# A hybrid attention and DeltaNet decoder block on eight cores: first loads and rope table of the next sequence moved into the feed-forward, GpSimd's zeroing of QK cut into pieces

## The chip, the cores and the metric

The kernel runs on 8 cores of one Trainium2 chip. Each core computes two of 16 sequences, one after the other, with no exchange between cores. The metric is the device time of the slowest core in microseconds (us); lower is better.

## The reference, cut to what matters

One decoder layer with two groups of heads side by side, then a SwiGLU feed-forward and a final norm:

```
h = rmsnorm(x, norm1_g);  proj = h @ w_in
q, k_cmp, k_slc, k_win = partial_rope(..., positions)      # first 16 of 64 columns of each head are turned
o_nsa = gates * (compressed + selected + window attention) # 8 heads, 2 key groups
o_gdn = gated DeltaNet of silu(conv(qkv))                  # 4 heads of 128, chunks of 64
x = x + concat(rmsnorm(o_nsa), gated_rmsnorm(o_gdn)) @ w_out
x = x + (silu(h2 @ w_gate) * (h2 @ w_up)) @ w_down         # h2 = rmsnorm(x, norm2_g)
out = rmsnorm(x, final_g)
```

x is 16 x 2048 x 1024 float32, d_ff is 2816. Rope's angle is position times eight fixed frequencies, so its sine and cosine depend on `positions` alone.

## The kernel before, in words

Every engine has a program written out by hand (`pe_program`, `act_program`, `dve_program`, `pool_program`, `sp_program`, lines 1697 to 1768). Instructions of one engine run in written order; between engines there are semaphores, kept by the class `Sig`: `up` names an event, `wait_ge` waits for it. For each sequence s the stages are: proj, gproj, mix (attention and recurrence interleaved), out, ffn. After each, `barrier` (line 390) makes every engine wait for the last event of all others; SyncE's last events include the landing of the output stores.

**Projection of the attention half** (`pe_proj`, `act_proj`, `dve_proj`, `sp_norm`). The sequence has 16 tiles of 128 tokens. For a tile, SyncE loads x into one of three buffers `n_xt` (line 456; from the fourth tile on, once the norm of the tile three before has read it). ScalarE squares and sums it and makes 1/rms by Ln and Exp (`act_norm`). VectorE scales it to bfloat16 `n_hn` (`dve_normed`, line 503). TensorE transposes it (line 527), and VectorE writes `hT` with the gain (`dve_transposed`). TensorE multiplies hT with the weights `wqk` (16 matmuls of 512 columns) and `wtm` (8 of 288). ScalarE copies the result to `tok`, VectorE turns the rope columns into `tok` (line 718), TensorE transposes tok, and both copy the transposed heads from PSUM into `QK` and `KV` (lines 646 and 694). VectorE's order in a tile: hT of the next tile, the normed tile after that, rope, a small copy `graw`, the copies of the tile before.

Ahead of the first tile, VectorE computes rope's angles (`dve_norm`, line 472: a cast, products, reduction to half a turn) and ScalarE their sine into `tab` (line 513). It needs the position (`posi`) and the constants of `sp_consts_first`: the 776 KB table `cbf` (identity, masks), frequencies and gain. All engines wait for these through `first_in`.

**GpSimd in this stage** (`pool_load_proj`, `pool_proj`, lines 532 to 571) issues the weight loads (`wqk`, `wtm`, `w1` and `w2` of the compression, four gate-side weights `gwb`), then fills small tiles with constants (`Vtok`'s ones, `kcT`, `vca`, `selb`, `hid`), and last it zeroes partitions 64 to 95 of QK, 32 x 16384 elements (line 569) and 32 x 4096 (line 570). These rows carry the selection mask's part of keys and queries; the slots 8 and 9 get a selector table from DRAM (`esel`, line 467) instead. In sequence 0, ten more loads of constants follow `esel` on SyncE's queue, ahead of the load of the fourth tile.

**Feed-forward** (`pool_ffn`, `pe_ffn`, `act_ffn`, `dve_ffn`, `sp_ffn`, lines 1600 to 1694). Two halves of 1024 tokens; in each, 22 chunks of 128 columns of gate and up, two token blocks for each chunk, written as `actT`, then eight tiles of the down projection, the residual and the final norm (`fin`). TensorE uses six PSUM banks in turn, so that it comes back to a bank three products later. GpSimd loads the gate and up weights three chunks ahead, SyncE loads the residual `x2` and stores the output.

**Memory.** Arenas lay tiles over one another by stage. Before, the projection's weights, x buffers and tables lie on space that the feed-forward uses for `wd` and `actT`, so nothing of the next sequence can be loaded until the barrier behind the feed-forward.

Of the kernel before, what the change touches and what calls it, by code (L numbers as in the profile page):

```python
# [158 lines left out]
def build_program(tables, learning):  # L159
# [109 lines left out]
    tab = al("tab", [128, 2, NT, 16], F32)  # L269
    KV0 = al.at  # L270
# [9 lines left out]
    wqk = al("wqk", [128, 2, 8, 512], BF16)  # L280
    wtm = al("wtm", [128, 8, NTM], BF16)
# [13 lines left out]

    n_xt = [al(f"n_xt{i}", [128, D], F32) for i in range(3)]
    al = Arena(XB0, "n")
    n_junk = al("junk", [128, D], BF16)
    n_stat = al("stat", [128, NT, 2], F32)
    posi = al("posi", [128, NT], I32)  # L300
    posf = al("posf", [128, NT], F32)
    assert al.at <= AC0
    al = Arena(AC0, "n")
    n_hn = [al(f"hn{i}", [128, D], BF16) for i in range(2)]
    angi = al("angi", [128, 2, NT, 16], I32)
    ang = al("ang", [128, 2, NT, 16], F32)
# [52 lines left out]
    al = Arena(V0, "f")  # L359
    actT = al("actT", [128, NFC, 1024], BF16)  # L360
# [171 lines left out]
    def pool_load_proj(e, s):  # L532
# [24 lines left out]
    def pool_proj(e, s):  # L557
# [8 lines left out]
        for i in range(4):  # L566
            e.memset(hid[i][:], 0.0).then_inc(*p_pool.up(("cmp0", s)))
# [1324 lines left out]
```

## Time and profile before

| | us |
|---|---|
| median of 3 runs (2678.36 to 2774.76) | 2678.4 |
| the profiled execution | 2677.95 |
| its span on the slowest core (core 1) | 2676.4 |
| spans of the eight cores | 2658.3 to 2676.4 |
| TensorE busy | 2279.4 (85%) |
| VectorE busy | 1427.0 (53%) |
| ScalarE busy | 1315.7 (49%) |
| GpSimd busy | 673.2 (25%) |
| mean granted clock of TensorE, core 1 | 0.940 |

The span runs from the first to the last instruction on one core. The engines are called PE (TensorE), DVE (VectorE), ACT (ScalarE), POOL (GpSimd) and SP (SyncE) in the rows. An idle time in brackets stands ahead of an instruction, with what ended it. POOLq and SPq are the queues that issue transfers. In names of tiles, `s_gn_xt` is n_xt, `s_nhn` is n_hn, `s_nang` rope's angles, `s_f...` tiles of the feed-forward. Line numbers are those of the kernel before.

### The profile page before, as it was taken

The numbers are of one execution on the slowest core, as the hardware profiler recorded it, in microseconds if no ns is written. First come the engines' busy times: TensorE is split into PE (matmuls) and PEld (weight loads), VectorE is DVE, ScalarE is ACT, GpSimd is POOL, SyncE is SP. The second block draws the span as 40 slices with busy tenths as digits, with TensorE's granted clock in tenths as the row PEclk, the third lists the DMA queues.
The fourth block names the chain that finished last, engine by engine and source line by source line (L and its number), as shares of the span: only waits on it lengthen the run. The fifth ranks groups of instructions, "written<-read, shape, count | busy, mean of one in ns | idle before, by whom it ended". The sixth has DMA issues, their size and how long they took to land.

```text
span 2676.4 us, 53127 instructions; the slowest of 8 cores (2658.3 to 2676.4 us)
## 1 busy us (share of the span) xinstructions
PE 2279.4 (85%) x17716; PEld 1295.3 (48%) x17716; DVE 1427.0 (53%) x2761; ACT 1315.7 (49%) x2751; POOL 673.2 (25%) x943
## 2 busy tenths in 40 slices
PE   3989678787879999999959896777778799999997
PEld 2644356565654444444425443565556544444443
DVE  5758677777656212211267686777676562122122
ACT  3868467777873111211147774677778631112111
POOL 3001135545540120010030111454555402200100
PEclk9989889998999999999979897899989899999999
DMA  7112000000008774352261110000000177734422
GB/s 167 64 17 32 1 6 6 6 6 6 10 6 263 123 116 97 103 79 48 102 163 48 21 29 1 6 6 6 6 6 10 40 256 118 118 87 103 79 55 87
DMA packets 65688, 167.52 MB, mean 63 GB/s; under 512 B 8976, under 2 KB 9104, under 8 KB 64656
## 3 DMA queue, kind: packets, MB, share of 16 engines
q0 software_dynamic: 40176, 77.85, 18.7%
q1 hardware_dynamic: 25248, 86.27, 9.4%
q8 instruction: 151, 2.47, 0.4%
q14 instruction: 113, 0.93, 0.1%
HBM read 208.37 MB, written 33.55 MB: 90 GB/s over the span
## 4 chain that ended last, share of the span: by engine, by line
PE 63%; DVE 15%; issue 9%; ACT 8%; DMA 2%; POOL 2%; DVEq 1%; ACTq 0%; SPq 0%; POOLq 0%
PE ps L400 61%; DVE s_gacc L414 4%; ACT s_PT L403 2%; DMA s_oxt<-x 1%; ACT s_gacc L403 1%; DVE s_sm L406 1%; DVE s_Sst L406 1%; ACT s_gxbuf L403 1%; DVE s_gM L406 1%; DVEq L59 1%; DMA s_gn_xt<-x 1%; DVE s_impsum L406 1%; ACT s_gq L403 1%; DVE s_selb L411 1%; ACT s_gX L403 1%
## 5 line engine op out<-in xcount | busy, mean ns | idle before, releaser
L403 ACT ACTIVATE s_PT<-ps 128x512 bf16<-128x512 f32 (+3 forms) x1152 | 520.7, 507 | 207.0 <-PE ps L400 197.9
L400 PE MATMUL ps<-s_hT,s_fwgu 128*128 128x512 bf16 x2816 | 612.4, 381 | 4.2 <-DVE s_hT L406 4.2
L400 PEld LDWEIGHTS ps<-s_hT,s_fwgu 128*128 128x128 bf16 x2816 | 276.4, 98 | 339.4 <-issue 10.0
L406 DVE TENSOR_TENSOR s_factT<-ps,s_fsgt 128x512 bf16<-128x512 f32 x176 | 121.7, 692 | 486.7 <-PE ps L400 479.3
L400 PE MATMUL ps<-s_QK 96*128 96x512 bf16 (+3 forms) x1088 | 367.7, 349 | 15.3 <-ACT s_PT L403 11.1
L403 ACT ACTIVATE s_fsgt<-ps 128x512 bf16<-128x512 f32 x176 | 105.1, 597 | 485.0 <-PE ps L400 485.0
L400 PE MATMUL ps<-s_Vtok,s_PT 128*128 128x65 bf16 x3296 | 285.7, 198 | 24.4 <-DVE s_onsa L406 18.3
L400 PE MATMUL ps<-s_fwd,s_factT 128*128 128x512 bf16 x1408 | 304.5, 379 | 0.0
L400 PEld LDWEIGHTS ps<-s_Vtok,s_PT 128*128 128x128 bf16 x3296 | 221.0, 101 | 125.4 <-issue 51.6
L414 DVE SCALAR_TENSOR_TENSOR s_gacc<-s_gxbuf,s_convw,s_gacc 128x512 f32<-128x512 f32 x288 | 213.9, 750 | 55.5 <-ACT s_gacc L403 27.8
L400 PE MATMUL ps<-s_hT,s_gwb 128*128 128x512 bf16 x1024 | 238.0, 383 | 6.0 <-DVE s_nbeta L410 6.0
L1510 POOL DMA_DIRECT2D s_fwgu<-wg x88 | 47.0, 534 | 757.9 <-PE ps L400 753.6
L400 PEld LDWEIGHTS ps<-s_fwd,s_factT 128*128 128x128 bf16 x1408 | 137.7, 98 | 166.2
L400 PE MATMUL ps<-s_cbf 128*128 128x128 bf16 (+1 forms) x768 | 188.8, 247 | 0.0
L406 POOL TENSOR_TENSOR s_onsa<-s_onsa,s_tmpo 128x256 f32<-128x256 f32 x128 | 92.7, 724 | 324.7 <-DVE s_tmpo L406 319.5
L403 ACT ACTIVATE s_fjunk<-s_fx3t 128x1024 bf16<-128x1024 f32 x32 | 33.8, 1056 | 254.7 <-DVE s_fx3t L406 254.7
L400 PEld LDWEIGHTS ps<-s_hT,s_gwb 128*128 128x128 bf16 x1024 | 94.8, 98 | 108.6 <-issue 11.2
L400 PEld LDWEIGHTS ps<-s_QK 96*128 96x128 bf16 x1088 | 111.0, 102 | 39.0 <-issue 24.7
L406 DVE TENSOR_TENSOR s_fx3t<-ps,s_fx2t 128x512 f32<-128x512 f32 x64 | 44.2, 691 | 157.5 <-PE ps L400 157.5
L406 DVE TENSOR_TENSOR s_gM<-ps,s_gM 128x512 bf16<-128x512 f32 x160 | 109.5, 684 | 29.1 <-PE ps L400 28.1
L400 PE MATMUL ps<-s_wqk,s_hT 128*128 128x512 bf16 x512 | 121.0, 391 | 0.0
L1192 DVE CAST s_gY<-ps 128x512 bf16<-128x512 f32 x128 | 88.0, 687 | 50.8 <-PE ps L400 49.3
(219 smaller groups left out, 3667.8 us busy)
## 6 DMA issues: line engine op xcount, KB each, us to landing
s_fwgu<-wg POOLq DMA_DIRECT2D x88, 256.0 KB, 4.1
s_fwgu<-wu POOLq DMA_DIRECT2D x88, 256.0 KB, 5.0
s_gn_xt<-x SPq DMA_DIRECT2D x32, 512.0 KB, 4.4
s_oxt<-x SPq DMA_DIRECT2D x32, 512.0 KB, 8.4
x2s<-s_ox2t SPq DMA_DIRECT2D x32, 512.0 KB, 6.3
s_fx2t<-x2s SPq DMA_DIRECT2D x32, 512.0 KB, 4.0
out<-s_fx3t SPq DMA_DIRECT2D x32, 512.0 KB, 2.9
s_fwd<-wd POOLq DMA_DIRECT2D x44, 256.0 KB, 6.3
```

Of the source, the lines that this page charges most:

```text
L59: e.wait_ge(self.sem, v)
L400: return e.matmul(out, lhsT, rhs, start=start, stop=stop, skip_group_check=skip)
L403: return e.activation(out=out, in_=in_, func=func, **kw)
L406: return e.tensor_tensor(out=out, in0=in0, in1=in1, op=op)
L411: return e.tensor_scalar(out=out, in0=in0, scalar1=s1, scalar2=s2, op0=op0, op1=op1)
L414: return e.scalar_tensor_tensor(out=out, in0=in0, scalar=scalar, in1=in1, op0=op0, op1=op1)
L1192: e.tensor_copy(out=Y[i % 2][1 - l % 2][:], in_=v4(rec_bank(f"Y{l}", i))).then_inc(*r_dve.up((f"Y{l}", s, i)))
L1510: e.dma_start(out=wgu[rg][:], in_=wg_d[u % NFC]).then_inc(*wgu_in[rg].up((s, u), 16))
```

## The change

Five things are changed together.

1. Memory: `actT` is split in two (`actTa` on QK's first slots, `actTb`), and x buffers 0 and 1, `wqk`, `wtm`, `gwb`, rope's table, angles and position get space of their own behind the feed-forward's tiles. The third x buffer stays on shared space.
2. The next sequence's first loads go out during the feed-forward: GpSimd issues wqk, wtm and the four gwb behind its last gate and up weights; SyncE issues the position at the stage's start and x0 and x1 ahead of the last store.
3. Rope's table of the next sequence is made in the feed-forward: VectorE's angles ahead of the fifth chunk's products, ScalarE's sine ahead of the seventh chunk.
4. GpSimd's zeroing becomes ten memsets of 32 x 2048, each behind the rope of a tile (tiles 3 to 12). Its constants that need `cbf` wait for `first_in` alone; w1, w2 and, in sequence 0, gwb are issued behind the fourth normed tile.
5. In sequence 0, wqk and wtm are issued at once; the position goes first on SyncE's queue; only 264 KB of cbf are loaded at first; esel and the other constants go out ahead of x8 instead of x3. TensorE's wait for esel moves to the end of the stage.

```diff
-    tab = al("tab", [128, 2, NT, 16], F32)
...
+    n_hn = [al(f"n_hn{i}", [128, D], BF16) for i in range(2)]
+    n_junk = al("n_junk", [128, D], BF16)
+    n_stat = al("n_stat", [128, NT, 2], F32)
+    n_xt2 = al("n_xt2", [128, D], F32)
...
-    actT = al("actT", [128, NFC, 1024], BF16)
+    actT_a = Arena(Q0, "f")("actTa", [128, 8, 1024], BF16)
+    al = Arena(F0, "f")
+    actT_b = al("actTb", [128, NFC - 8, 1024], BF16)
...
+    al = Arena(al.at, "p")
+    n_xt = [al(f"xt{i}", [128, D], F32) for i in range(2)] + [n_xt2]
+    wqk = al("wqk", [128, 2, 8, 512], BF16)
+    wtm = al("wtm", [128, 8, NTM], BF16)
+    GW0 = al.at
+    gwb = [al(f"wb{i}", [128, 1024], BF16) for i in range(4)]
+    tab = al("tab", [128, 2, NT, 16], F32)
...
     def sp_consts_first(e):
-        for out, in_ in ((cbf[:], cbf_d[:]), (ropec[:], ropec_d[:]), (g1T[:], g1_d[:])):
+        for out, in_ in ((ropec[:], ropec_d[:]), (g1T[:], g1_d[:]), (cbf[:, 0:1056], cbf_d[:, 0:1056])):
...
     def sp_norm(e, s):
-        e.dma_start(out=posi[:], in_=pos_d[s]).then_inc(*pos_in.up(s, 16))
-        for i in range(1 if s == 0 else 0, NT):
-            if i == 3:
+        for i in range(2 if s else 1, NT):
+            if i == 8:
...
-    def act_norm(e, s, i):
-        if i == 0:
-            n_dve.wait_ge(e, ("angle", s))
-            act(e, tab[:], ang[:], AF.Sin, scale=6.283185).then_inc(*n_act.up(("tab", s)))
+    def act_rope(e, s):
+        n_dve.wait_ge(e, ("angle", s))
+        act(e, tab[:], ang[:], AF.Sin, scale=6.283185).then_inc(*n_act.up(("tab", s)))
...
+        first_in.wait_ge(e, "all")
+        for g in range(2):
+            e.tensor_copy(out=vca[g][:, 65:97], in_=ovl).then_inc(*p_pool.up(("cmp0", s)))
+
+    def pool_rows(e, s):
+        for n, slot in enumerate((0, 1, 2, 3, 4, 5, 6, 7, 10, 11)):
+            p_dve.wait_ge(e, ("rope", s, n + 3))
+            p_pool.wait_ge(e)
+            e.memset(QK[64:96, slot, :], 0.0).then_inc(*p_pool.up(("rows", s)))
...
         pe_norm(e, s, 0)
-        esel_in.wait_ge(e, s)
...
         const_in.wait_ge(e, "all")
+        esel_in.wait_ge(e, s)
...
-        p_pool.wait_ge(e, ("ones", s))
+        if s == 0:
+            act_rope(e, s)
         act_norm(e, s, 0)
         act_norm(e, s, 1)
+        p_pool.wait_ge(e, ("ones", s))
...
     def pool_ffn(e, s):
...
+        if s + 1 < NSEQ:
+            pool_load_first(e, s + 1)
+            n_act.wait_ge(e, ("tab", s + 1))
+            for w in range(4):
+                pool_load_gwb(e, s + 1, w)
...
     def act_ffn(e, s):
         for th in range(2):
             for fc in range(NFC):
+                if th == 0 and fc == 6 and s + 1 < NSEQ:
+                    act_rope(e, s + 1)
...
     def dve_ffn(e, s):
         for th in range(2):
             for fc in range(NFC):
+                if th == 0 and fc == 4 and s + 1 < NSEQ:
+                    dve_rope(e, s + 1)
...
     def sp_ffn(e, s):
...
+        if s + 1 < NSEQ:
+            sp_load_x(e, s + 1, 0)
+            sp_load_x(e, s + 1, 1)
         store(NT - 1)
...
     def pool_program(e):
-        first_in.wait_ge(e, "all")
         for s in range(NSEQ):
+            if s == 0:
+                pool_load_first(e, s)
+            pool_proj(e, s)
+            n_dve.wait_ge(e, ("hn", s, 3))
             pool_load_proj(e, s)
-            pool_proj(e, s)
+            if s == 0:
+                for w in range(4):
+                    pool_load_gwb(e, s, w)
+            pool_rows(e, s)
```

On GpSimd, from the end of sequence 0's feed-forward into sequence 1 (wqk, wtm and gwb are projection weights, w_99 and w_100 the compression's), before:

```order
L1511 DMA s_fwgu_187<-wu 128x1024
L534 DMA s_wqk<-wqk 128x4096 x2
L535 DMA s_wtm<-wtm 128x2304
L536 DMA s_w_99<-w 128x4096
L537 DMA s_w_100<-w 128x192
L555 DMA s_gwb_102<-wfm 128x1024
L555 DMA s_gwb_103<-wfm 128x1024
L555 DMA s_gwb_104<-wfm 128x1024
L555 DMA s_gwb_105<-wfm 128x1024
L558 MEMSET s_Vtok 128x64
```

and now, with the names s_pwqk, s_pwtm and s_pwb for the same weights:

```order
L1527 DMA s_fwgu_174<-wu 128x1024
L544 DMA s_pwqk<-wqk 128x4096 x2
L545 DMA s_pwtm<-wtm 128x2304
L565 DMA s_pwb_195<-wfm 128x1024
L565 DMA s_pwb_196<-wfm 128x1024
L565 DMA s_pwb_197<-wfm 128x1024
L565 DMA s_pwb_198<-wfm 128x1024
L568 MEMSET s_Vtok 128x64
```

The order is nearly the same; the stage's barrier, which is no row, stood ahead of wqk and stands ahead of Vtok now, and the compression's weights have left this place.

On GpSimd, the zeroing in sequence 1, before:

```order
L567 MEMSET s_hid_92 128x128
L567 MEMSET s_hid_93 128x128
L569 MEMSET s_QK 32x16384
L570 MEMSET s_QK 32x4096
L779 MEMSET s_gxbuf_106 128x3
```

and now:

```order
L576 MEMSET s_hid_92 128x128
L579 COPY s_vca_77<-s_cbf 128x32
L579 COPY s_vca_78<-s_cbf 128x32
L548 DMA s_w_96<-w 128x4096
L549 DMA s_w_97<-w 128x192
L585 MEMSET s_QK 32x2048 x10
L795 MEMSET s_gxbuf_104 128x3
```

Two memsets became ten, each with a wait of its own for a tile's rope, and the compression's weights are issued ahead of them.

On SyncE, from the last output stores of sequence 0 into sequence 1 (s_nposi is the position, s_gn_xt the x buffers), before:

```order
L1691 DMA s_fx2t_198<-x2s 128x1024
L1686 DMA out<-s_fx3t_199 128x1024
L1686 DMA out<-s_fx3t_200 128x1024
L463 DMA s_nposi<-pos 128x16
L460 DMA s_gn_xt_114<-x 128x1024
L460 DMA s_gn_xt_115<-x 128x1024
L460 DMA s_gn_xt_116<-x 128x1024
L467 DMA s_QK<-esel 32x2048 x2
```

and now (s_pxt_191, s_pxt_192 and s_n_xt_103 are the x buffers):

```order
L1718 DMA s_fx2t_186<-x2s 128x1024
L1711 DMA out<-s_fx3t_187 128x1024
L467 DMA s_pxt_191<-x 128x1024
L467 DMA s_pxt_192<-x 128x1024
L1711 DMA out<-s_fx3t_188 128x1024
L467 DMA s_n_xt_103<-x 128x1024
L467 DMA s_pxt_191<-x 128x1024
```

x0 and x1 moved ahead of the last store, and the selector table and the position are gone from here.

## Rows read from the trace of the kernel before

**Rows 1.** The page of the slowest core: its first line.
```profile
span 2676.4 us, 53127 instructions; the slowest of 8 cores (2658.3 to 2676.4 us)
```

**Rows 2.** Timeline of 0 to 40 us: start us, us, engine, line, operation [idle before <-releaser].
```profile
10.09 0.17 DVE L476 CAST s_nposf<-s_nposi 128x16 f32<-128x16 int32 x1 [8.75 <-DMA s_nposi<-pos]
...
10.42 1.22 POOL L534 DMA_DIRECT2D s_wqk<-wqk  x2 [9.73 <-DMA s_g1T<-g]
...
15.44 0.69 DVE L406 TENSOR_TENSOR s_nang<-s_nang,s_tab 128x512 f32<-128x512 f32 x1
...
16.52 1.28 ACT L403 ACT_TABLE_LOAD   x1 [16.52 <-POOL s_kcT L560]
...
18.67 13.74 POOL L569 MEMSET s_QK<- 32x16384 bf16 x1
...
21.82 15.15 DVE L410 TENSOR_SCALAR s_nhn<-s_gn_xt,s_nstat 128x1024 bf16<-128x1024 f32 x2 [5.68 <-ACT s_nstat L403]
...
32.37 4.05 POOL L570 MEMSET s_QK<- 32x4096 bf16 x1
...
36.89 1.20 DVE L406 TENSOR_TENSOR s_hT<-ps,s_g1T 128x1024 bf16<-128x1024 bf16 x1
...
39.05 5.25 PE L400 MATMUL ps<-s_wqk,s_hT 128*128 128x512 bf16 x16
```

**Rows 3.** Timeline of 50 to 56 us, sequence 0, the fourth tile.
```profile
52.35 1.06 ACT L403 ACTIVATE s_njunk<-s_gn_xt 128x1024 bf16<-128x1024 f32 x1 [6.59 <-DMA s_gn_xt<-x]
...
55.26 0.61 PE L527 MATMUL ps<-s_cbf,s_nhn 128*128 128x128 bf16 x8 [4.65 <-DVE s_nhn L410]
```

**Rows 4.** Timeline of TensorE, sequence 0: its last tile's query matmuls.
```profile
126.19 3.62 PE L400 MATMUL ps<-s_wqk,s_hT 128*128 128x512 bf16 x16
```

**Rows 5.** The same tile of sequence 1.
```profile
1454.01 3.62 PE L400 MATMUL ps<-s_wqk,s_hT 128*128 128x512 bf16 x16
```

**Rows 6.** Timeline of 1334 to 1374 us, from one sequence to the next.
```profile
1334.73 1.46 PE L400 MATMUL ps<-s_fwd,s_factT 128*128 128x512 bf16 x6
...
1343.77 1.05 POOL L534 DMA_DIRECT2D s_wqk<-wqk  x2 [102.68 <-DMA out<-s_fx3t]
...
1352.72 13.74 POOL L569 MEMSET s_QK<- 32x16384 bf16 x1
...
1356.98 14.03 DVE L410 TENSOR_SCALAR s_nhn<-s_gn_xt,s_nstat 128x1024 bf16<-128x1024 f32 x2 [5.38 <-ACT s_nstat L403]
...
1373.09 5.53 PE L400 MATMUL ps<-s_wqk,s_hT 128*128 128x512 bf16 x16
```

**Rows 7.** Timeline of 1402 to 1411 us, one tile of sequence 1 in its stride.
```profile
1402.50 1.06 ACT L403 ACTIVATE s_njunk<-s_gn_xt 128x1024 bf16<-128x1024 f32 x1
...
1404.51 0.75 DVE L410 TENSOR_SCALAR s_nhn<-s_gn_xt,s_nstat 128x1024 bf16<-128x1024 f32 x1 [0.67 <-ACT s_nstat L403]
...
1406.29 0.39 DVE L406 TENSOR_TENSOR s_tok<-s_rt,s_rt 128x224 bf16<-128x224 f32 x1
...
1407.94 1.23 DVE L406 TENSOR_TENSOR s_hT<-ps,s_g1T 128x1024 bf16<-128x1024 bf16 x1
...
1409.84 0.75 DVE L410 TENSOR_SCALAR s_nhn<-s_gn_xt,s_nstat 128x1024 bf16<-128x1024 f32 x1 [0.67 <-ACT s_nstat L403]
```

**Rows 8.** A group of VectorE, 200 to 1000 us: xcount | busy us, mean ns | idle before.
```profile
L1108 DVE COPY s_QK<-ps 32x2048 bf16<-32x2048 bf16 x8 | 9.8, 1222 | 8.5 <-PE ps L1018 8.4
```

**Rows 9.** The same for GpSimd over the whole span.
```profile
L406 POOL TENSOR_TENSOR s_gEA<-s_gEb,s_gEA 128x512 f32<-128x512 f32 x32 | 40.5, 1267 | 18.1 <-ACT s_gEb L403 16.3 <-POOL s_gEA L406 0.2
```

**Rows 10.** Page, part 5: VectorE in the feed-forward: xcount | busy us, mean ns | idle before.
```profile
L406 DVE TENSOR_TENSOR s_factT<-ps,s_fsgt 128x512 bf16<-128x512 f32 x176 | 121.7, 692 | 486.7 <-PE ps L400 479.3
```

**Rows 11.** DMA issues of 0 to 160 us: KB each, median us to landing.
```profile
s_gn_xt<-x SPq DMA_DIRECT2D x16, 512.0 KB, 4.4
s_wqk<-wqk POOLq DMA_DIRECT2D x2, 1024.0 KB, 15.9
...
s_negA<-gdnc SPq DMA_DIRECT2D x1, 2.0 KB, 37.0
```

More of the change, by code:

```diff
@@ L284, in build_program @@
     posT = al("posT", [128, 2, 16], BF16)
-    assert al.at <= B0
+    n_hn = [al(f"n_hn{i}", [128, D], BF16) for i in range(2)]
+    n_junk = al("n_junk", [128, D], BF16)
+    n_stat = al("n_stat", [128, NT, 2], F32)
+    n_xt2 = al("n_xt2", [128, D], F32)
+    PROJ_END = al.at
     al = Arena(B0, "g")
-    gwb = [al(f"wb{i}", [128, 1024], BF16) for i in range(4)]
-    XB0 = al.at
     xbuf = [al(f"xbuf{i}", [128, 515], F32) for i in range(2)]
-    AC0 = al.at
     acc = [al(f"acc{i}", [128, 512], F32) for i in range(2)]
@@ L294, in build_program @@
     sqb = [al(f"sqb{i}", [128, 512], BF16) for i in range(2)]
[L296 to L306, printed above, removed]
+    CONV_END = al.at
     al = Arena(B0)
@@ L365, in build_program, with actT @@
     f_stat = al("stat", [128, 8], F32)
+    assert PROJ_END <= al.at
+    al = Arena(al.at, "p")
+    n_xt = [al(f"xt{i}", [128, D], F32) for i in range(2)] + [n_xt2]
+    wqk = al("wqk", [128, 2, 8, 512], BF16)
+    wtm = al("wtm", [128, 8, NTM], BF16)
+    assert CONV_END <= al.at
+    GW0 = al.at
+    gwb = [al(f"wb{i}", [128, 1024], BF16) for i in range(4)]
+    tab = al("tab", [128, 2, NT, 16], F32)
+    al = Arena(GW0, "r")
+    angi = al("angi", [128, 2, NT, 16], I32)
+    ang = al("ang", [128, 2, NT, 16], F32)
+    posi = al("posi", [128, NT], I32)
+    posf = al("posf", [128, NT], F32)
+    def actT(fc):
+        return actT_a[:, fc, :] if fc < 8 else actT_b[:, fc - 8, :]
     n_pe, n_act, n_dve = sig("norm_pe"), sig("norm_act"), sig("norm_dve")
@@ L426, in sp_consts_first @@
     def sp_consts_first(e):
-        for out, in_ in ((cbf[:], cbf_d[:]), (ropec[:], ropec_d[:]), (g1T[:], g1_d[:])):
+        for out, in_ in ((ropec[:], ropec_d[:]), (g1T[:], g1_d[:]), (cbf[:, 0:1056], cbf_d[:, 0:1056])):
             e.dma_start(out=out, in_=in_).then_inc(*first_in.up("all", 16))
     def sp_consts(e):
-        for out, in_ in ((selc[:].rearrange("p a b -> p (a b)"), selc_d[:]), (nsag[:], nsag_d[:]), (cf32[:], cf32_d[:]),
+        for out, in_ in ((cbf[:, 1056:NCBF], cbf_d[:, 1056:NCBF]), (selc[:].rearrange("p a b -> p (a b)"), selc_d[:]), (nsag[:], nsag_d[:]), (cf32[:], cf32_d[:]),
                          (convw[:].rearrange("p a b -> p (a b)"), convw_d[:]), (gng[:], gng_d[:]), (g2T[:], g2_d[:]),
@@ L460, in sp_load_x, with sp_load_pos @@
         e.dma_start(out=n_xt[i % 3][:], in_=x_d[s, i * 128:(i + 1) * 128, :]).then_inc(*xt_in[i % 3].up((s, i), 16))
+    def sp_load_pos(e, s):
+        e.dma_start(out=posi[:], in_=pos_d[s]).then_inc(*pos_in.up(s, 16))
     def sp_norm(e, s):
[L463 to L465 removed]
+        for i in range(2 if s else 1, NT):
+            if i == 8:
                 for g in range(2):
@@ L563, in pool_proj @@
             e.memset(vca[g][:, 64:65], 1.0).then_inc(*p_pool.up("m"))
-            e.tensor_copy(out=vca[g][:, 65:97], in_=ovl).then_inc(*p_pool.up("m"))
         e.memset(selb[:], 0.0).then_inc(*p_pool.up("m"))
         for i in range(4):
-            e.memset(hid[i][:], 0.0).then_inc(*p_pool.up(("cmp0", s)))
-        p_pool.wait_ge(e)
-        e.memset(QK[64:96, 0:8, :], 0.0).then_inc(*p_pool.up("m"))
-        e.memset(QK[64:96, 10:12, :], 0.0).then_inc(*p_pool.up("m"))
-        p_pool.at["rows", s] = p_pool.n
+            e.memset(hid[i][:], 0.0).then_inc(*p_pool.up("m"))
+        first_in.wait_ge(e, "all")
[6 more added lines that the diff above has]
+            e.memset(QK[64:96, slot, :], 0.0).then_inc(*p_pool.up(("rows", s)))
     def pe_proj(e, s):
```

22 lines of the change are left out of this document (11 added, 11 removed).

## The prediction

> **What bounds the kernel now.** I read the page first, then the timeline at the start and between the two sequences, then one tile in its stride. The span is 2676.4 us [rows 1] and TensorE is busy for 85% of it (the table above), so a change that adds no matmul can win only where TensorE stands still. The timeline shows two such holes, both ahead of the projections, with the same chain in each.
>
> In the first, TensorE's first projection matmul starts at 39.05 us [rows 2]. The reader is to see two steps ahead of it. The norm and the rope table come first: VectorE computes the angles from 10.09 to 16.13 us (15.44 plus 0.69), ScalarE loads a table at 16.52, and the first normed tile could be written from 21.82. Then two VectorE instructions of the shape that takes 0.75 us in stride [rows 7] take 15.15 us together, because GpSimd zeroes QK for 13.74 us from 18.67 and for 4.05 us more from 32.37. VectorE gets through the first one as the long memset ends and through the second as the short one ends, and hT follows at 36.89. The memset, not the loads, sets this start.
>
> In the second hole TensorE ends the feed-forward at 1336.19 us (1334.73 plus 1.46) and projects from 1373.09: 36.9 us. Everyone waits for the last output store, which lands before 1343.77, then the table and the norm run, and two normed tiles take 14.03 us behind the same memset [rows 6]. A third, small hole: in sequence 0 the fourth tile waits for its x (ScalarE 6.59 us, TensorE 4.65 us) [rows 3]. From the first to the last query matmuls sequence 0 takes 126.19 - 39.05 = 87.1 us and sequence 1 takes 1454.01 - 1373.09 = 80.9 us [rows 2, 4 to 6], so that hole costs 6.2 us in all, with the slower matmuls after it.
>
> **The start of sequence 0.** Without a memset in the way the chain is made of rows: table load to first normed tile 21.82 - 16.52 = 5.30; the second norm of ScalarE behind it, which I take as 2.01, the time from a Square to its normed tile in stride (1402.50 to 1404.51) [rows 7]; the second tile 0.75; hT 1.20; and 39.05 - 36.89 - 1.20 = 0.96 to the first matmul [rows 2]. From 16.52 that gives 26.7. ScalarE no longer waits for GpSimd's ones, but for the angles alone: 0.4 earlier. The angles need the position and the three first constants; 512 KB of the mask table no longer stand ahead of them, but 2 MB of weights now run beside them. An x tile of 512 KB lands in 4.4 us (median) [rows 11]; so I bound this by 3 us earlier (most of such a landing) and 3 us later, and take 0.8 earlier. First matmul at 25.5: gain 13.5 us. The weights are issued near 1 us instead of 10.42 and took 15.9 us (median) to land among the constants [rows 11]; that is 17 to 20, so they are in time, and late only if they take over 24.
>
> **The x tiles of sequence 0.** x3 now goes out at 22 us into queues that hold little, so the 6.2 us go. What is late next? On SyncE's queue two selector loads and ten constants now stand ahead of x8. They go out once the fifth tile is normed, near 42 us by tiles of 5.33 us (1404.51 to 1409.84) [rows 7]; at 0.61 us an issue (1.22 for two) [rows 2] x8 is issued near 50. Its Square is due near 60. Meanwhile GpSimd has issued 2 MB (w1, the first four gate weights) after the fourth normed tile, some 37 us. The row on negA shows what a small transfer meets between such neighbours: 2 KB, 37.0 us [rows 11]. x8 will land between 55 and 68; a late one costs 0 to 10 us, and I take 4 (as x3 in the row, a little less).
>
> On that queue, the Trainium skill's DMA: Bandwidth & Descriptors (Arbitration) says that each DMA engine takes turns between the queues, a packet at a time, so small transfers wait out the large ones. The 37.0 us of 2 KB agree. By it x8 would be late rather than in time.
>
> **The hole between the sequences.** The three weight loads, four gate weights, position, table and x0, x1 now lie in the feed-forward. What stays: the store (until 1343.8), then Square to normed tile 2.01, twice, as above: the second normed tile starts at 1347.8; then 0.75, 1.20 and 0.96: first matmul at 1350.7 against 1373.09, a gain of 22.4 us. x2 leaves after the store and has 5 us. TensorE still stands still for 14 us, so its first 16 matmuls should again take 5.53 instead of 3.62 us [rows 4, 6]; nothing changes there. GpSimd's small memsets (until some 2.6 us after the barrier) may hold the first normed tile by 0.4 us, which the second norm hides.
>
> **The zeroing in ten pieces.** A piece of 32x2048 is not in the trace; by length it is 13.74 / 8 = 1.72 or 4.05 / 2 = 2.02 us [rows 2]. It starts when rope of a tile is written (1406.29 plus 0.39), and the next instruction of the kind that was held, the next normed tile, comes at 1409.84, 3.2 us later [rows 7]. In between VectorE only reads PSUM: copies, and hT. Are such instructions held? In the mixers 2048-element copies from PSUM take 1222 ns each, eight of them, while GpSimd runs instructions of 1267 ns around them [rows 8, 9]; that is no more than 0.6 ns an element, no room for a hold. So I take nothing. The other bound is a hold of every piece: VectorE has 0.67 us to spare per tile [rows 7], so 2.02 - 0.67 = 1.35 us on each of 20 tiles, 27 us.
>
> The page SBUF — State Buffer of the Trainium skill (Who interferes with whom) says that GpSimd and VectorE share one pair of ports, held for a whole instruction by whoever came first, and only against VectorE's two-port or two-input forms. The 15.15 us of rows 2 agree. By it the pieces cost nothing while they end before the next normed tile, and up to 2.02 us each if they start over a microsecond late.
>
> **The feed-forward as cover.** The angles are one VectorE block of 6.0 us (10.09 to 16.13) behind the eighth product. VectorE stands idle 486.7 / 176 = 2.8 us ahead of each product of 0.69 us [rows 10], so a product comes every 3.5 us, and TensorE comes back to a bank only three products later, some 10 us: the block fits, with 3 to 4 us to spare. ScalarE's sine with two table loads (1.28 each [rows 2], and some 0.6 for itself) is 3.2 us, less than that period of 3.5 us: one product comes late by about 0.4 us, within the same slack. Uncovered, both would be 9 us. The weight loads go out after the last gate weights, three chunks ahead of the second down projection, whose x2 tiles are already there; that nothing waits is worth 0, and at worst 10 us as for x8. The store of tile 15 has x0 and x1 ahead of it on SyncE, issued some 9 us before it is due.
>
> **The sum.** 13.5 + 6.2 - 4 + 22.4 + 0 + 0 = 38.1 us. The profiled execution took 2677.95 us, 1.5 beyond its span; the median of the runs is 2678.4. So 2677.95 - 38.1 = 2639.9, about 2640 us, 1.4% less. A measurement of this kernel can tell about 2% (53.6 us) from no change: the likeliest result lies inside that.
>
> **Rivals.** First: sequence 0 is bound by its transfers. Weights that land at 28 instead of 20 and x8 at 68 take 12 us: 2652. For it speaks negA's 37.0 us; against it, that 2 MB of weights shared the queues with the same constants and still took 15.9.
>
> Second: the pieces hold VectorE's PSUM instructions too: 38.1 - 27 = 11 us of gain, 2667. Against it stand the 1222 ns copies.
>
> Third, the slower side: the same hold with TensorE falling to its lower clock. Place: the ten tiles per sequence that carry a piece. If TensorE stands still in each, its matmuls run as after the hole, 5.53 instead of 3.62 us, so each tile loses 1.35 + 1.91 = 3.26 us, 65 in all: 2705 us, slower by 1%. From 1.9 us a tile on (38.1 / 20) it eats the whole gain. For it: after 4.65 us of waiting in rows 3 the tiles lost 6.2. Against: needs the hold itself and a low clock at every piece.
>
> Fourth: the change doesn't do what it says at the hole between the sequences, because something else of the old chain (a load, the table, GpSimd's work) is still waited for there, and the start stays near 1373: 2662. Against it: all of it is issued over 80 us before the end.
>
> **Chances.** Forecast, 2630 to 2648: 0.66. Transfers: 0.17. Fourth: 0.06. Pieces: 0.06. Slower: 0.03. A further 0.02 for a gain beyond 53.6 us, which would need nearly all 75 us of both holes. The range leaves out the second, third and last: 2628 to 2662. Over 2% faster 0.03, within 2% 0.95, over 2% slower 0.02.
>
> **What would show it.** In the changed profile: the first query matmul near 25.5 us; two normed tiles of 0.75 us each ahead of it; no wait of TensorE at the fourth tile and a wait of up to 5 us near the ninth; 14 us between the last down matmul and the first projection matmul of sequence 1; VectorE's copies as short beside a 32x2048 memset as without; tiles of 5.33 us; the feed-forward of sequence 0 as long as that of sequence 1. A tile period over 6 us, or a hole of over 25 us between the sequences, would prove me wrong.

## The result, and the profile after

The changed kernel takes 2663.4 us (median of 3) against 2678.4 for the kernel before (median of 3): the ratio is 0.9942, interval 0.9926 to 0.9958, so some 15 us or 0.6% less. I had forecast 2640 and a range of 2628 to 2662: the sign was right, the size was not, and the result lies outside the range. (Some executions of every kernel here, the kernel before included, are disturbed and some per cent longer; the times and ratios given leave them out, so that for some kernels one time is left, or none.)

Of the 38.1 us that I had summed, 15 came. The profiled execution took 2664.11 us. The first lines of its page, against [rows 1] and the table above:

```profile
span 2662.6 us, 53188 instructions; the slowest of 8 cores (2646.2 to 2662.6 us)
PE 2279.7 (86%) x17716; PEld 1294.3 (49%) x17716; DVE 1398.6 (53%) x2761; ACT 1312.4 (49%) x2749; POOL 674.0 (25%) x959
```

TensorE does the same work (2279.4 before), and VectorE is busy for 28 us less: 26 of them are the four normed tiles that a memset held ([rows 2] and [rows 6]), which are short again. The slowest core is core 5 now and was core 1 before. The sum of its stretches is the whole difference of the spans:

| stretch, slowest core, us | before | after | difference | forecast |
|---|---|---|---|---|
| start to first query matmul, sequence 0 | 39.05 | 43.06 | +4.0 | -13.5 |
| from there to the last tile's query matmuls | 87.14 | 90.41 | +3.3 | -2.2 |
| last tile to the end of the feed-forward | 1209.99 | 1208.86 | -1.1 | 0 |
| last down matmul to first query matmul, sequence 1 | 36.91 | 14.65 | -22.3 | -22.4 |
| the rest, sequence 1 | 1303.3 | 1305.6 | +2.3 | 0 |

One term came in as worked out (22.3 of 22.4). The other two missed by 17.5 and 5.5, and those two are 23.0 of the 24.3 us by which this table falls short of 38.1. The last row and the third say nothing: from the first query matmul of sequence 1 to its end the eight cores take 1299.7 to 1306.7 us before and 1300.4 to 1306.2 now, and from the last tile to the end of the feed-forward 1202.6 to 1210.0 and 1202.2 to 1211.2.

**The start of sequence 0.** The timeline of the changed kernel, core 5, from the start to the first query matmul:

```profile
1.06 0.39 SPq L470 DMA_DIRECT2D s_rposi<-pos  x1
1.51 0.42 SPq L467 DMA_DIRECT2D s_pxt<-x  x1
1.55 1.20 POOL L544 DMA_DIRECT2D s_pwqk<-wqk  x2 [0.86 <-POOLq L160]
...
2.44 0.43 SPq L435 DMA_DIRECT2D s_g1T<-g  x1
...
2.91 1.05 SPq L435 DMA_DIRECT2D s_cbf<-cbf  x1
...
26.93 0.21 DVE L485 CAST s_rposf<-s_rposi 128x16 f32<-128x16 int32 x1 [25.59 <-DMA s_cbf<-cbf]
...
38.30 0.75 DVE L417 TENSOR_SCALAR s_n_hn<-s_pxt,s_n_stat 128x1024 bf16<-128x1024 f32 x1 [5.38 <-ACT s_n_stat L410]
...
40.22 0.75 DVE L417 TENSOR_SCALAR s_n_hn<-s_pxt,s_n_stat 128x1024 bf16<-128x1024 f32 x1 [1.17 <-ACT s_n_stat L410]
...
43.06 4.96 PE L407 MATMUL ps<-s_pwqk,s_hT 128*128 128x512 bf16 x16
```

Read it from the bottom. The two normed tiles take 0.75 us each, as forecast, and not 15.15 [rows 2]. From the cast to the first matmul it is 43.06 - 26.93 = 16.1 us; my chain had 25.5 - 9.3 = 16.2. So the chain is right, and all of the miss sits ahead of it: the cast starts at 26.93 and not at 9.3, since VectorE waits 25.59 us for `cbf`. The list of transfers of the first 12 us says why. It gives each load, its KB and the median us from issue to landing:

```profile
s_pwqk<-wqk POOLq DMA_DIRECT2D x2, 1024.0 KB, 16.1
s_pxt<-x SPq DMA_DIRECT2D x2, 512.0 KB, 14.6
s_pwtm<-wtm POOLq DMA_DIRECT2D x1, 576.0 KB, 23.9
...
s_cbf<-cbf SPq DMA_DIRECT2D x1, 264.0 KB, 23.8
s_rposi<-pos SPq DMA_DIRECT2D x1, 8.0 KB, 1.6
s_ropec<-ropec SPq DMA_DIRECT2D x1, 16.0 KB, 13.3
s_g1T<-g SPq DMA_DIRECT2D x1, 4.0 KB, 19.6
```

The position, issued half a microsecond ahead of the weights, lands in 1.6 us. Everything that SyncE issues beside the weights takes 13 to 24 us, the 4 KB of gain among it (19.6).

**The x tiles of sequence 0.** The wait at the fourth tile [rows 3] is gone, and a larger one stands at x8, the x of the ninth tile. SyncE's queue and what waited, same core:

```profile
59.41 1.37 SPq L476 DMA_DIRECT2D s_QK<-esel  x2
...
66.25 3.03 SPq L442 DMA_DIRECT2D s_dtb<-gdnc  x1
69.31 2.65 SPq L442 DMA_DIRECT2D s_negA<-gdnc  x1
72.12 1.69 SPq L467 DMA_DIRECT2D s_n_xt<-x  x1
...
85.37 1.06 ACT L410 ACTIVATE s_n_junk<-s_n_xt 128x1024 bf16<-128x1024 f32 x1 [8.17 <-DMA s_n_xt<-x]
...
88.28 1.01 PE L537 MATMUL ps<-s_cbf,s_n_hn 128*128 128x128 bf16 x8 [7.32 <-DVE s_n_hn L417]
89.08 5.83 PE L407 MATMUL ps<-s_pwqk,s_hT 128*128 128x512 bf16 x16
```

The twelve issues ahead of x8 take 59.41 to 71.96, 12.6 us in place of the 7.3 that I had worked out, and x8 lands 13 us after its issue. TensorE waits 7.32 us and its next 16 matmuls take 5.83 instead of 3.62: 9.5 us, nearly all of the surplus of this sequence over the other (90.41 against 1437.44 - 1356.98 = 80.46, 10.0). All eight cores wait here, 4.4 to 8.1 us. At the fourth tile only cores 1 and 5 waited before (4.65 and 5.29 us), and core 3, which did not, was only 2.1 us shorter than core 1. So the 6.2 us that I had counted as a gain were a gain of two cores, and most of them could not show in the time of the slowest.

**Between the sequences.** The last down matmuls, then the chain of sequence 1, against [rows 6]:

```profile
1339.14 3.19 PE L407 MATMUL ps<-s_fwd,s_factTb 128*128 128x512 bf16 x14
...
1350.21 1.06 ACT L410 ACTIVATE s_n_junk<-s_pxt 128x1024 bf16<-128x1024 f32 x1 [5.11 <-DMA out<-s_fx3t]
...
1352.22 0.75 DVE L417 TENSOR_SCALAR s_n_hn<-s_pxt,s_n_stat 128x1024 bf16<-128x1024 f32 x1 [5.66 <-ACT s_n_stat L410]
...
1354.14 0.75 DVE L417 TENSOR_SCALAR s_n_hn<-s_pxt,s_n_stat 128x1024 bf16<-128x1024 f32 x1 [1.17 <-ACT s_n_stat L410]
...
1356.98 5.07 PE L407 MATMUL ps<-s_pwqk,s_hT 128*128 128x512 bf16 x16
```

TensorE ends at 1342.33 and projects from 1356.98. The hole is 14.1 to 15.0 us on the eight cores (36.7 to 37.6 before). What is left is the store and the norm of two tiles.

**The pieces, and the feed-forward as cover.** One piece in sequence 0 with what VectorE did beside it, then rope's angles in the feed-forward:

```profile
76.21 0.56 DVE L710 COPY s_QK<-ps 64x768 bf16<-64x768 bf16 x1
76.26 1.80 POOL L585 MEMSET s_QK<- 32x2048 bf16 x1 [3.53 <-DVE s_graw L736]
76.69 0.28 DVE L711 COPY s_KV<-ps 64x256 bf16<-64x256 bf16 x1
...
907.70 24.55 PE L407 MATMUL ps<-s_hT,s_fwgu 128*128 128x512 bf16 x113
...
914.90 0.26 DVE L485 CAST s_rposf<-s_rposi 128x16 f32<-128x16 int32 x1
...
920.25 0.69 DVE L413 TENSOR_TENSOR s_rang<-s_rang,s_ptab 128x512 f32<-128x512 f32 x1
```

A piece takes 1.80 us (I had 1.72 to 2.02). The copies from PSUM beside it take 0.56 and 0.28 us, as in the tiles of this timeline that have no memset. The angle block takes 6.0 us (914.90 to 920.94), and TensorE's 113 matmuls from 907.70 on (until 932.25) run through it without a gap. Twelve normed tiles of sequence 1 (1365.4 to 1425.2) take 752 to 754 ns each, the shortest and the longest.

### The profile page after: what moved, and what is told of

It reads as the page before. It is cut to its first block, busy times and chain, and to the rows that moved or that the text cites. A ratio compares the mean times of both kernels' runs of the same rounds, so it can differ in the third digit from the quotient of the medians.

```text
span 2662.6 us, 53188 instructions; the slowest of 8 cores (2646.2 to 2662.6 us)
## 1 busy us (share of the span) xinstructions
PE 2279.7 (86%) x17716; PEld 1294.3 (49%) x17716; DVE 1398.6 (53%) x2761; ACT 1312.4 (49%) x2749; POOL 674.0 (25%) x959
## 4 chain that ended last, share of the span: by engine, by line
PE 63%; DVE 15%; issue 9%; ACT 8%; DMA 3%; POOL 1%; DVEq 1%; SPq 1%; ACTq 0%; POOLq 0%
PE ps L407 61%; DVE s_gacc L421 4%; ACT s_PT L410 2%; DMA s_oxt<-x 1%; ACT s_gacc L410 1%; DMA s_cbf<-cbf 1%; DVE s_sm L413 1%; ACT s_gxbuf L410 1%; DVE s_gM L413 1%; DVE s_Sst L413 1%; DVEq L59 1%; DVE s_impsum L413 1%; ACT s_gq L410 1%; DVE s_selb L418 1%; ACT s_gX L410 1%
## 5 line engine op out<-in xcount | busy, mean ns | idle before, releaser
L421 DVE SCALAR_TENSOR_TENSOR s_gacc<-s_gxbuf,s_convw,s_gacc 128x512 f32<-128x512 f32 x288 | 213.8, 750 | 55.3 <-ACT s_gacc L410 27.7
L407 PE MATMUL ps<-s_hT,s_pwb 128*128 128x512 bf16 x1024 | 237.5, 382 | 6.0 <-DVE s_nbeta L417 6.0
L413 DVE TENSOR_TENSOR s_factTb<-ps,s_fsgt 128x512 bf16<-128x512 f32 x112 | 77.4, 691 | 309.3 <-PE ps L407 309.3
L407 PE MATMUL ps<-s_fwd,s_factTb 128*128 128x512 bf16 x896 | 203.8, 379 | 0.0
L407 PEld LDWEIGHTS ps<-s_hT,s_pwb 128*128 128x128 bf16 x1024 | 94.6, 98 | 108.2 <-issue 10.4
L407 PEld LDWEIGHTS ps<-s_fwd,s_factTb 128*128 128x128 bf16 x896 | 87.7, 98 | 105.7
L413 DVE TENSOR_TENSOR s_factTa<-ps,s_fsgt 128x512 bf16<-128x512 f32 x64 | 44.1, 691 | 172.5 <-PE ps L407 171.4
L407 PE MATMUL ps<-s_fwd,s_factTa 128*128 128x512 bf16 x512 | 121.0, 379 | 0.0
```

What stands on the lines that cost most here:

```text
L407: return e.matmul(out, lhsT, rhs, start=start, stop=stop, skip_group_check=skip)
L413: return e.tensor_tensor(out=out, in0=in0, in1=in1, op=op)
L421: return e.scalar_tensor_tensor(out=out, in0=in0, scalar=scalar, in1=in1, op0=op0, op1=op1)
```

## The experiments

None of the kernels below leaves out a part of the reference. Theory A: the transfers of sequence 0 are the missing 23 us, in two separate places. 2.6 MB of weights (two of 1024 KB and 576) in GpSimd's queue from 1.55 us on keep the first constants from landing (17.5 us), and ten constants ahead of x8, with w1 and the gate weights beside them, keep x8 (5.5 us beyond my term). The rivals: that the constants are late through SyncE's own order (x0 ahead of them) and not through the weights; that the pieces cost something after all; that the hole between the sequences closed for another reason than the loads and the table.

**Weights behind the first constants.** The changed kernel, with one wait ahead of wqk in sequence 0:

```diff
             if s == 0:
+                first_in.wait_ge(e, "all")
                 pool_load_first(e, s)
```

> The changed kernel, with one wait put back: in sequence 0 GpSimd issues wqk and wtm only once the three first constants have landed. Theory A (the weights issued at 1.5 us crowd the first constants, whose last landed at 26.7 us in the changed kernel): the constants land at 6 to 9 us, the angles start there, and the first query matmul of core 5 starts at 24 to 29 us instead of 43.1; the weights are needed by then and land near 24 to 27. Time about 17 us below the changed kernel, 2645 to 2650, a ratio of 0.987 to 0.990 against before. Theory B (the constants are late because of their own queue: the order position, x0, frequencies, gain, table, or the piece of 264 KB): the constants still land after 20 us and nothing is won, 2662 to 2666.

Three times, 2645.7, 2650.2 and 2657.3; ratio to before 0.9908 (0.9872 to 0.9944). Profile of the last of them, core 3:

```profile
8.16 0.17 DVE L485 CAST s_rposf<-s_rposi 128x16 f32<-128x16 int32 x1 [6.83 <-DMA s_cbf<-cbf]
8.60 1.20 POOL L544 DMA_DIRECT2D s_pwqk<-wqk  x2 [7.92 <-DMA s_cbf<-cbf]
...
26.70 3.57 PE L407 MATMUL ps<-s_pwqk,s_hT 128*128 128x512 bf16 x8 [1.50 <-DMA s_pwqk<-wqk]
```

`cbf` lands 5.1 us after its issue instead of 23.8, and the first query matmul comes at 25.5 to 28.4 us on the eight cores (41.0 to 43.4 without the wait). This is the first half of theory A. Now the weights themselves are last, by 1.5 us. TensorE's wait at x8 stays, 3.0 to 6.9 us. In this execution cores 2 and 3 took 96 and 97 us over the sixteen tiles of sequence 0, where the others took 83 to 91, so the start is to be read from it, and the total only roughly.

**SyncE's order alone.** The changed kernel, the weights at once as they were, the three constants ahead of the position and x0:

```diff
+        sp_consts_first(e)
         sp_load_pos(e, 0)
         sp_load_x(e, 0, 0)
-        sp_consts_first(e)
```

> The changed kernel (weights of sequence 0 issued at 1.5 us) with the three first constants ahead of the position and x0 on SyncE's queue. Theory A (each turn of GpSimd's large packets holds up the small ones of SyncE's queue): the constants are still slow, since they need some ten turns on each engine, but no longer stand behind x0: last landing at 8 to 16 us instead of 26.7; the position and x0 land after 20 us instead, so that the first query matmul starts at 33 to 42 us. Theory C (only the order on SyncE's own queue matters): the constants land by 6 us, x0 by 10, and the first query matmul starts before 28 us.

One time, 2659.2. Transfers of its first 12 us:

```profile
s_cbf<-cbf SPq DMA_DIRECT2D x1, 264.0 KB, 12.5
s_ropec<-ropec SPq DMA_DIRECT2D x1, 16.0 KB, 1.7
s_g1T<-g SPq DMA_DIRECT2D x1, 4.0 KB, 1.9
s_rposi<-pos SPq DMA_DIRECT2D x1, 8.0 KB, 18.4
```

The frequencies and the gain, which now go out ahead of the weights, land in 1.7 and 1.9 us instead of 13.3 and 19.6. The 8 KB position, which had taken 1.6 when it was first, takes 18.4 when it is fourth, behind `cbf` in its own queue, and the cast waits for it until 20.98. The first query matmul comes at 36.6 to 37.6 us. So SyncE's order decides who is late, and the weights that someone is: this order has 5 us of the 17.5. Another order was not run. With the position ahead of the constants as well, `cbf` (14.66 here) and then x0 would be last; x0 is issued at 2.92 here and lands 23.0 us later, and from the Square of x0 to the first query matmul it is 8.0 us in the changed kernel (35.02 to 43.06). That makes some 34 us, an estimate, so order alone might have half of the 17.5. The Trainium skill's DMA: Bandwidth & Descriptors (Queues, rings and completion order, on arbitration) says that each DMA engine takes turns between its queues, a whole packet at a time. The rows fit that, though none of them shows a single packet: what moves a load of 8 KB from 1.6 to 18.4 us is not its own size but what is under way, in its own queue and in the other, when it is issued.

**Where x8's wait comes from.** Both kernels have the wait of the first experiment. The first issues SyncE's ten constants behind the last x tile; the second leaves them, and issues w1, w2 and the gate weights behind the tenth normed tile:

```diff
             if i == 8:
...
-                if s == 0:
-                    sp_consts(e)
             sp_load_x(e, s, i)
+        if s == 0:
+            sp_consts(e)
```

> e1 (weights of sequence 0 wait for the first constants) with the ten constants of sequence 0 on SyncE's queue behind the last x tile instead of ahead of x8; the two selector loads stay. Theory A (x8 is late because ten issues and their small packets stand ahead of it on its own queue): TensorE's idle of 4.6 to 6.9 us near 70 us goes, to under 1 us, the last tile of sequence 0 starts about 82 to 84 us behind the first instead of 88 to 90 on an undisturbed die, and the time falls by 5 to 8 us against e1's undisturbed executions (2645 to 2650), to 2639 to 2643. Theory B (x8 is late because of the weights on GpSimd's queue, w1 and gwb, whatever stands on its own): an idle of 3 us or more stays.

```diff
-            n_dve.wait_ge(e, ("hn", s, 3))
+            n_dve.wait_ge(e, ("hn", s, 9 if s == 0 else 3))
             pool_load_proj(e, s)
```

> e1 with w1, w2 and the four gate weights of sequence 0 issued behind the tenth normed tile instead of the fourth; the constants stand ahead of x8 as in the change. Theory A (the issues on x8's own queue alone): x8 is still issued some 8 us late and TensorE's idle near 70 us stays at 3 us or more. Theory B (the packets of w1 and gwb): it goes, under 1 us. If both are needed for the stall, it also goes here and in e5.

With the constants last: median 2640.0 (2638.5 to 2643.4), ratio 0.9852 (0.9829 to 0.9874). No core waits at x8, and first to last tile takes 80.5 to 81.9 us. The same kernel was run again on another chip:

> The kernel of e5 again, unchanged, with more rounds, to compare with e10 and before: 2638 to 2643 us, a ratio of 0.983 to 0.987.

It took 2640.4, ratio 0.9865 (0.9849 to 0.988).

With w1 late instead: one time, 2641.1, and no wait at x8 either. So neither load is the cause alone. It takes both, the constants ahead of x8 in its own queue and w1 with the gate weights beside them. On core 4 the ten constants now go out in 0.42 to 0.51 us each, and the twelve issues take 43.20 to 48.96, 5.8 us in place of 12.6: the same issues on the same queue are slow only beside w1 and the gate weights. This kernel also shows what a piece costs out of place. Its pieces stand behind the tenth normed tile, by when seven are due, and they run back to back:

```profile
75.58 14.04 POOL L585 MEMSET s_QK<- 32x2048 bf16 x7
75.87 2.06 DVE L417 TENSOR_SCALAR s_n_hn<-s_pxt,s_n_stat 128x1024 bf16<-128x1024 f32 x1 [0.67 <-ACT s_n_stat L410]
...
84.20 0.61 PE L537 MATMUL ps<-s_cbf,s_n_hn 128*128 128x128 bf16 x8 [0.64 <-DVE s_n_hn L417]
```

The normed tile takes 2.06 to 2.31 us instead of 0.75, and TensorE waits 0.47, 0.64 and 0.64 us in three tiles.

**The first constants ahead of x0 as well.** The kernel with the constants last, and in `sp_program` `sp_consts_first` ahead of `sp_load_x(e, 0, 0)`:

> e5 (weights of sequence 0 wait for the first constants, the ten later constants last) with the three first constants ahead of x0 on SyncE's queue. The constants should land 1 to 2 us earlier, at 5 to 7 us, and with them angles, weights and the first query matmul: 24 to 27 us instead of 26 to 29; the time 1 to 2 us below e5, 2638 to 2640. Rival: x0 or the weights end the start, and nothing changes, 2640. No difference beyond the measurement is expected by either.

On core 0 the cast starts at 6.62 us, and on the eight cores the first query matmul comes at 25.1 to 26.1 us, as the prediction had it (25.5). On core 0 TensorE waits 2.43 us of that for wqk. Median 2638.3 of 3, ratio 0.9859 (0.9838 to 0.988): not to be told from the 2640.4 that the kernel without this edit takes beside it. The cast starts at 6.0 to 7.7 us on the eight cores instead of 8.2 to 10.3, some 2 us earlier. Part of that goes into the wait for wqk, which is 1.35 to 2.78 us on seven of the cores, against at most 1.90 without the edit.

**Pieces alone.** The kernel before, with only the zeroing in pieces (the same loop behind rope, in `pool_proj`):

> The kernel before, with the zeroing alone changed: the ten memsets of 32x2048 behind rope of tiles 3 to 12 in both sequences, everything else as before. If the long memset was what set both starts, the normed tiles take 0.75 us each, the first query matmul of sequence 0 moves from 39.1 to 27 to 30 us (the weights, landing at 29 at the latest, may end it) and that of sequence 1 from 37 us to 25 to 27 us behind the last down matmul. Time 16 to 24 us below before, 2655 to 2662: more than the whole change won. Rival: the weights, issued at 10.4 us and 1343.8 us, are the next to be late by more, 34 us and 31 us; then 5 to 12 us are won, 2666 to 2673.

Median 2670.4 of 8, ratio 0.9976 (0.9959 to 0.9993). The first query matmul comes at 30.6 to 32.8 us instead of 38 to 40, and waits for wqk (5.13 us on core 4), which goes out at 10.14. I had expected 27 to 30; the weights are late, as the rival had it. The hole between the sequences is 24.5 to 29.0 us instead of 37. Both starts together are 15 to 22 us earlier, core by core, and 6.7 arrive (against 2677.1 beside it). Part of the rest stands at the fourth tile, whose x is now due before it lands: the wait of 4.65 us in [rows 3] is 1.5 to 13.1 us on the eight cores, on core 4

```profile
56.85 1.01 PE L527 MATMUL ps<-s_cbf,s_nhn 128*128 128x128 bf16 x8 [13.08 <-DVE s_nhn L410]
```

The changed kernel has esel and the constants ahead of x8 and not of x3, so that this wait is gone there.

**Loads alone.** The reverse: the changed kernel with the two whole memsets back, right behind `pool_proj` and so ahead of w1.

```diff
-        for n, slot in enumerate((0, 1, 2, 3, 4, 5, 6, 7, 10, 11)):
...
+        e.memset(QK[64:96, 0:8, :], 0.0).then_inc(*p_pool.up(("rows", s)))
+        e.memset(QK[64:96, 10:12, :], 0.0).then_inc(*p_pool.up(("rows", s)))
```

> The changed kernel, with the zeroing as two memsets of 32x16384 and 32x4096 again, behind GpSimd's constants and ahead of tile 0's norm. If VectorE's normed tile is held by them wherever they meet: between the sequences the second normed tile waits for the end of the long memset (about 1360 us) and the first query matmul comes 27 to 33 us behind the last down matmul instead of 14.7. In sequence 0 the long memset starts at 27 us, when the first constants have landed, and ends at 41, so the first normed tile of 38.3 is held to 41 and the second to 45: the first query matmul at 48 to 50 instead of 43.1. Time 17 to 25 us above the changed kernel. If the pieces were not what shortened the hole, it stays at 14.7 us.

One time, 2693.5, 30 us above the changed kernel where I had expected 17 to 25, and slower than before. Between the sequences it is as expected (26.9 to 27.7 us; the second normed tile takes 13.46). In sequence 0 I had expected 48 to 50 for the first query matmul and it came at 56.7 to 58.7, since the memset, which now waits for `cbf` as VectorE does, meets the angle block and not the norm:

```profile
26.43 13.74 POOL L583 MEMSET s_QK<- 32x16384 bf16 x1
27.16 13.16 DVE L417 TENSOR_SCALAR s_rang<-s_rang 128x256 f32<-128x256 f32 x1
40.12 3.65 POOL L584 MEMSET s_QK<- 32x4096 bf16 x1
40.43 3.63 DVE L493 CAST s_rangi<-s_rang 128x512 int32<-128x512 f32 x1
```

An instruction of 0.29 us takes 13.16, and one of 0.43 takes 3.63. The memset holds VectorE here for its whole length, in the table as in the norm. The two TENSOR_TENSOR ahead of these rows are not held: they run from 26.30 on, into the memset, and take 0.76 us as in the changed kernel. Between the sequences the moved loads win some 10 us without the pieces (27 instead of 37); they lose them, and more, at the start of sequence 0, where they let the memset begin together with the angles (57 to 59 instead of 38 to 40).

**Pieces in another place.** The changed kernel with each piece behind `hT` of a tile instead of behind its rope:

```diff
-            p_dve.wait_ge(e, ("rope", s, n + 3))
+            n_dve.wait_ge(e, ("hT", s, n + 4))
```

> The changed kernel, with each piece behind hT of a tile (the fifth to the fourteenth) instead of behind a tile's rope, so that it starts about 0.7 us ahead of VectorE's next normed tile and ends about 1.1 us after its start. If the hold is by form (the normed tile, in its two-port form, waits for the memset's end; copies from PSUM don't): in the ten tiles of each sequence the normed tile takes 1.6 to 2.0 us instead of 0.75, the tile period grows by 0 to 0.6 us, and the time by 0 to 12 us. If a piece never holds VectorE, all stay 0.75 us.

One time, 2665.8 against 2663.4. Core 0:

```profile
1380.88 0.75 DVE L417 TENSOR_SCALAR s_n_hn<-s_pxt,s_n_stat 128x1024 bf16<-128x1024 f32 x1
1381.14 2.22 POOL L585 MEMSET s_QK<- 32x2048 bf16 x1 [4.63 <-DVE s_hT L413]
...
1385.71 1.80 POOL L585 MEMSET s_QK<- 32x2048 bf16 x1 [2.35 <-DVE s_hT L413]
1386.30 1.76 DVE L417 TENSOR_SCALAR s_n_hn<-s_pxt,s_n_stat 128x1024 bf16<-128x1024 f32 x1 [0.77 <-ACT s_n_stat L410]
...
1388.21 0.61 PE L537 MATMUL ps<-s_cbf,s_n_hn 128*128 128x128 bf16 x8 [0.19 <-DVE s_n_hn L417]
```

When the piece starts 0.6 us earlier, the normed tile takes 1.76; when the normed tile is first, the piece takes 2.22 instead of 1.80. The two cases take turns, so that only every other normed tile is long, and not all ten as I had expected. TensorE waits 0.19 us in each of those; from the first to the last tile sequence 1 takes 81.4 to 82.8 us instead of 79.9 to 81.5. SBUF — State Buffer in the Trainium skill (Who interferes with whom) gives the rule, that the shared ports belong for a whole instruction to whoever took them first. These rows agree, in both directions.

**Which load the hole between the sequences needs.** The changed kernel, once with rope's table (VectorE's angles too, which the cut leaves out) and the gate weights of sequence 1 behind the barrier again, once with wqk and wtm behind it:

```diff
-                if th == 0 and fc == 6 and s + 1 < NSEQ:
-                    act_rope(e, s + 1)
...
-        if s == 0:
-            act_rope(e, s)
+        act_rope(e, s)
```

> The changed kernel with rope's table of sequence 1 made behind the stage's barrier as before (angles, sine, both table loads), and the four gate weights behind the fourth normed tile; wqk, wtm, x0, x1 and the position still come during the feed-forward. If the table's chain was a part of the hole: the first query matmul of sequence 1 starts 6.0 (angles) plus 3.2 to 3.5 (sine, two table loads), so 23 to 25 us behind the last down matmul instead of 14.7, and the feed-forward of sequence 0 takes the same time within 1 us (its cover held). Time 8 to 10 us above the changed kernel.

```diff
         if s + 1 < NSEQ:
-            pool_load_first(e, s + 1)
...
-            if s == 0:
-                pool_load_first(e, s)
+            pool_load_first(e, s)
```

> The changed kernel with wqk and wtm of sequence 1 issued behind the stage's barrier again; position, table, x0, x1 and the four gate weights still come during the feed-forward. If these loads are a part of the hole: they are issued some 8 us behind the last down matmul and take 14 to 19 us to land, so TensorE waits for them and the first query matmul of sequence 1 starts 22 to 27 us behind the last down matmul instead of 14.7; time 8 to 12 us above the changed kernel. Rival: with no other load beside them they land in 7 us, and the hole stays below 17 us.

With the table behind the barrier there is no time to compare; the hole is 24.3 to 25.0 us on all cores, against 14.65, and the feed-forward is no shorter for the lack of it (1202.6 to 1208.8 us on cores 0 to 3 from the last tile to its end). The row of the first query matmul, core 0, where TensorE ends at 1335.03:

```profile
1359.50 5.33 PE L407 MATMUL ps<-s_pwqk,s_hT 128*128 128x512 bf16 x16
```

Angles, sine and norm follow one another there without a wait for a load, so it is the table and not the gate weights that this hole waits for. With wqk and wtm behind it: one time, 2672.9, and a hole of 22.6 to 26.5 us. Core 3:

```profile
1347.76 1.05 POOL L544 DMA_DIRECT2D s_pwqk<-wqk  x2 [99.33 <-DMA out<-s_fx3t]
...
1365.85 4.42 PE L407 MATMUL ps<-s_pwqk,s_hT 128*128 128x512 bf16 x10 [11.38 <-DMA s_pwqk<-wqk]
```

Either one left behind costs some 10 us, and both lie beside each other: the 22 us need the table, the weights and the pieces together. That x0, x1 and the position must be early too was not tried.

## Why the prediction was wrong in size

**The step that failed: the start of sequence 0.** I wrote of the constants that the weights now run beside them, bounded that "by 3 us earlier (most of such a landing) and 3 us later", and took 0.8 earlier. It was 17.6 us later. The row was there: negA, 2 KB, 37.0 us [rows 11]. I used it for x8, some lines further down, and not for the first constants, two of which (16 and 4 KB) are about as small, and which stand in the same queue with the same kind of neighbours. I had also put it the wrong way round in the first rival: "2 MB of weights shared the queues with the same constants and still took 15.9" is the time of the large load. The first constants had landed before the weights were issued [rows 2], so no row showed a small one beside them, and the right bound for such a landing was the 37.0 us of the nearest row (a wide one: negA also had the other constants ahead of it on its own queue, and the three took 13 to 24). The weights took 16.1 us and were in time, as I had said; they are not late, they make others late. With the one wait taken to its place the start was 25.5 to 28.4, and with the constants ahead of x0 it was 25.1 to 26.1.

**The term that was mis-sized: x8.** I took 4 us out of 0 to 10; it was 9.5. The mechanism was the one given: selectors and constants ahead of it, w1 beside it. It was larger because an issue on SyncE took up to 3.03 us beside w1 and not 0.61, which was GpSimd's [rows 2], so that x8 went out late, and landed 13 us later. TensorE's wait was then 7.32 us, not the 4.65 of the row that I had leaned on, with 2.2 us of slower matmuls behind it.

**The range.** Both errors are transfers of sequence 0, and my first rival (transfers bind sequence 0, 2652) named it. It had 12 us for it at the weights and x8, but nothing at the first constants, so its time too was short by 12. The fourth rival's 2662 is near the result, but its mechanism is not there: the hole closed to 14.65.

**What held.** The hole between the sequences: 14.65 against 14.5, and each of its parts is in the rows. The pieces at nothing: 0.56 and 0.28 us for the copies beside them, tiles of 5.33 us, so the second rival (27 us) and the third (slower, 65 us) have no row that speaks for them. The feed-forward as cover: from the last tile of sequence 0 to the end of its feed-forward the cores take what they took before. The wait at the fourth tile went, but by the metric it was not worth the 6.2 us that the sum gives it.

**What the first reading left out.** The prediction says that the memset, not the loads, set the start of sequence 0. It did, but with the pieces alone TensorE then waits 4.4 to 6.2 us for wqk, so the pieces alone had only 5.6 to 9.3 us of that start.

**A check of the sum.** The kernel with the weights waiting and the constants last has no wait at x8. In its first profiled execution it starts at 29.2 us on the slowest core. By my sum that is 38.1 + 4 - 3.7 = 38.4, so 2677.95 - 38.4 = 2639.6; that execution took 2643.4. In the profile of its second run it starts at 27.0, which gives 2637.4 against 2638.6. So the sum, put right in the two terms that failed, is 1 to 4 us too low, as it would be with too much for the fourth tile.

**What stays open.** How the constants and w1 share out x8's delay was tried only by taking each away. That the fourth tile's 6.2 us are what the sum has too much of is not shown. No run has the ordered loads with the whole memsets, and none has another order on SyncE with the weights at once.

## What to carry to other kernels

Before a large load is issued earlier, list the small loads that go out within its flight, and give each, as a bound, the landing time of a small load that the trace shows among such neighbours, whatever its own size: here 4 KB took 19.6 us. Let the large load wait for the few that head the critical chain; here one wait on GpSimd moved the first matmul from 42 to 27 us, and putting ten constants behind the last x tile as well took the kernel to 2640.

Cutting a memset that holds VectorE and moving the loads behind it are to be measured together: alone, the pieces gave 0.2% and the moved loads cost 0.6%, together with the loads put in order they gave 1.4%. Between the sequences each of the two alone won 8 to 13 us of the 22; it was at the start of sequence 0 that the moved loads cost time.

## What I had not expected of the hardware

- A load of 8 KB took 1.6 us when issued 0.5 us ahead of 2.6 MB of weights, and 18.4 when issued 0.9 us behind the first of them, with 284 KB ahead of it on its own queue.
- Issuing a DMA on SyncE took 0.43 us at the start, and 3.03 and 2.65 us for the last two of ten constants beside w1 and the gate weights (L442); the same two took 0.43 each with those weights out of the way. So a row of small constants can itself be a delay for what stands behind it.
- GpSimd's memset holds not only the normed tile but a float32 TENSOR_SCALAR (13.16 us for 0.29) and a cast (3.63 for 0.43), and is itself stretched by 0.42 us when VectorE came first.
